# First stage of a decoder block: splitting x tile by tile, and its first products between the tiles

## The diff under test

ScalarE and VectorE now do their steps tile by tile in an interleaved order; TensorE transposes tiles 0 to 2 ahead of the products and tile 3 between the products of tiles 1 and 2 of chunk 0, first half, and waits there for each tile's own split. A tile's two PSUM banks are now t and t + 4, those of its own products, and no longer 2t and 2t + 1. The number and size of the operations stay as they were.

```diff
 ScalarE
-            for t in range(NT):
-                squares(t, s_x[t], 16)
+            def x_split(t):
+                for q in range(2):
+                    act.wait_ge(tp_done, 2 * t + q + 1)
+                    nc.scalar.activation(t_four(0, 4 * q, t), ps[:, t + 4 * q, :].rearrange("p (k c) -> p k c", k=4),
+                                         ACT.Copy).then_inc(thi_done, 1)
+            squares(0, s_x[0], 16)
+            squares(1, s_x[1], 16)
             act.wait_ge(par_tp, 1)
             ...
-            for n in range(2 * NT):
-                if n == 4:
-                    hi1(0)
-                ...
+            x_split(0)
+            squares(2, s_x[2], 16)
+            x_split(1)
+            hi1(0)
+            squares(3, s_x[3], 16)
+            x_split(2)
+            x_split(3)
             for c in range(1, 6):
                 hi1(c)
 VectorE
-            for t in range(NT):
+            def x_norm(t):
                 rms(t, t, 0, sq_done, ms_done, rs_done)
                 normed(xn[:, t, :], t, 0, gbc[:, :]).then_inc(xn_done, 1)
+            def x_lo_split(t):
+                for q in range(2):
+                    dve.wait_ge(thi_done, 2 * t + q + 1)
+                    V.tensor_tensor(t_four(1, 4 * q, t), ps[:, t + 4 * q, :]..., t_four(0, 4 * q, t)...,
+                                    ALU.subtract).then_inc(tlo_done, 1)
+            x_norm(0)
+            x_norm(1)
+            x_lo_split(0)
+            x_norm(2)
+            x_lo_split(1)
+            lo1(0)
+            x_norm(3)
+            x_lo_split(2)
             dve.wait_ge(parr_done, 1)
             V.tensor_tensor(par_lo, ...).then_inc(parlo_done, 1)
-            for n in range(2 * NT):
-                if n == 4:
-                    lo1(0)
-                ...
+            x_lo_split(3)
             for c in range(1, 6):
                 lo1(c)
 TensorE
-            for t in range(NT):
+            def x_transposed(t):
                 pe.wait_ge(xn_done, t + 1)
                 if t == NT - 1:
                     pe.wait_ge(par_in, 2)
-                transposes(xn[:, t, :], t)
-            pe.wait_ge(tlo_done, 2 * NT)
+                for k in range(NK):
+                    i = nc.tensor.transpose(ps[:, t + 4 * (k // 4), (k % 4) * P:(k % 4 + 1) * P],
+                                            xn[:, t, k * P:(k + 1) * P], ident)
+                    if k % 4 == 3:
+                        i.then_inc(tp_done, 1)
+            for t in range(NT - 1):
+                x_transposed(t)
             ...
             for c in range(3):
                 pe.wait_ge(lo_done, c + 1)
                 for a in range(2):
                     for t in range(NT):
+                        if c == 0 and a == 0:
+                            if t == 2:
+                                x_transposed(NT - 1)
+                            pe.wait_ge(tlo_done, 2 * (t + 1))
                         i = att_products(c, a, t, True, True)
                 i.then_inc(used, 1)
```

More of the change, by code:

```diff
@@ L622, in _ @@
             nc.scalar.activation(par_round, par[:, 0:TAPS * NJ], ACT.Copy).then_inc(parr_done, 1)
-            for n in range(2 * NT):
-                if n == 4:
-                    hi1(0)
-                act.wait_ge(tp_done, n + 1)
-                t, k0 = n // 2, 4 * (n % 2)
-                nc.scalar.activation(t_four(0, k0, t), ps[:, n, :].rearrange("p (k c) -> p k c", k=4), ACT.Copy).then_inc(thi_done, 1)
+            x_split(0)
[5 more added lines that the diff above has]
+            x_split(3)
             for c in range(1, 6):
@@ L1018, in _ @@
             dve.wait_ge(s_gbc, 16)
-            for t in range(NT):
+            def x_norm(t):
                 rms(t, t, 0, sq_done, ms_done, rs_done)
                 normed(xn[:, t, :], t, 0, gbc[:, :]).then_inc(xn_done, 1)
+            def x_lo_split(t):
+                for q in range(2):
+                    dve.wait_ge(thi_done, 2 * t + q + 1)
+                    V.tensor_tensor(t_four(1, 4 * q, t), ps[:, t + 4 * q, :].rearrange("p (k c) -> p k c", k=4),
+                                    t_four(0, 4 * q, t).bitcast(F32), ALU.subtract).then_inc(tlo_done, 1)
+            x_norm(0)
[6 more added lines that the diff above has]
+            x_lo_split(2)
             dve.wait_ge(parr_done, 1)
             V.tensor_tensor(par_lo, par[:, 0:TAPS * NJ], par_round.bitcast(F32), ALU.subtract).then_inc(parlo_done, 1)
-            for n in range(2 * NT):
-                if n == 4:
-                    lo1(0)
[L1027 to L1030, removed]
+            x_lo_split(3)
             for c in range(1, 6):
```

## What the kernel has to compute

```python
def rms_norm(x, g):
    xf = x.astype(jnp.float32)
    y = xf * lax.rsqrt(jnp.mean(xf * xf, axis=-1, keepdims=True) + EPS)
    return (y * g.astype(jnp.float32)).astype(x.dtype)

# x: (1, 512, 1024) f32, w_in: (1024, 1924) f32
for i in range(DEPTH):                        # DEPTH = 1
    u = rms_norm(h, g_mix[i]) @ w_in[i]       # the stage that the change touches
    q, k, v, qi, ki, wi, cu = jnp.split(u, IN_SPLITS, axis=-1)
    ...                                       # rope, sparse attention, causal convolution, w_out
    y = moe(rms_norm(h, g_ffn[i]), ...)       # top 4 of 32 experts, 1024 -> 2048 and 1024 -> 1024
    ...                                       # per-layer embedding gate
return rms_norm(h, g_final)
```

## Where the time went without the edit

| what | before |
|---|---|
| time, median of 3 runs | 1608.07 us (1605.29 to 1611.16) |
| the profiled execution | 1608.32 us, its span 1606.5 us |
| mean granted TensorE clock | 0.971 |
| PE busy | 1528.7 us (95% of the span) |
| DVE busy | 1356.5 us (84%) |
| ACT busy | 1054.7 us (66%) |
| chain of waits, share of the span | PE 87%, DVE 6%, DMA 2%, ACT 2%, issue 2% |

### Its profile

The page is one execution under the profiler, slowest core; times in us unless marked ns, Lnnn a source line. Parts: engine busy times, 40 slices in busy tenths (PEclk is TensorE's granted clock), DMA queues, the critical chain, the costliest instruction groups (busy, mean ns, idle before and its releaser), DMA issues.

```text
span 1606.5 us, 21005 instructions
## 1 busy us (share of the span) xinstructions
PE 1528.7 (95%) x7018; PEld 1246.6 (78%) x7018; DVE 1356.5 (84%) x1328; ACT 1054.7 (66%) x976; POOL 308.4 (19%) x262
## 2 busy tenths in 40 slices
PE   5889799989999999999999999999999999999976
PEld 5677687867888888888888888888888888888765
DVE  4498785588999989999999998999999999899855
ACT  4235564427777777777777777777777777777635
POOL 0031001013222232222322223222232222320000
PEclk8989999869999999999999999999999999999989
DMA  6111000448999999999999999999999999999931
GB/s 247 53 53 53 27 1 20 183 182 305 360 351 359 359 355 360 360 359 361 357 349 352 364 357 361 358 366 363 360 360 350 350 370 356 364 365 359 360 115 66
DMA packets 93365, 455.87 MB, mean 284 GB/s; under 512 B 13297, under 2 KB 13961, under 8 KB 60489
## 3 DMA queue, kind: packets, MB, share of 16 engines
q1 hardware_dynamic: 83728, 437.66, 72.7%
q0 software_dynamic: 9216, 16.80, 2.8%
q10 hardware_dynamic: 376, 0.86, 0.2%
HBM read 451.08 MB, written 20.97 MB: 294 GB/s over the span
## 4 chain that ended last, share of the span: by engine, by line
PE 87%; DVE 6%; DMA 2%; ACT 2%; issue 2%; SPq 0%; DVEq 0%; POOLq 0%; ACTq 0%
PE ps L1524 25%; PE ps L1526 25%; PE ps L1528 25%; PE ps L1844 2%; PE ps L1813 2%; PE ps L1784 2%; PE ps L1651 1%; PE ps L1806 1%; PE ps L1678 1%; DVE h L1433 1%; PE ps L1642 1%; PE ps L1583 1%; PE ps L1680 1%; PE ps L1679 1%; DVE work L1101 1%
## 5 line engine op out<-in xcount | busy, mean ns | idle before, releaser
L1012 DVE TENSOR_TENSOR w_lo<-raw_a,w_hi 128x2048 fp32r<-128x2048 f32 (+1 forms) x265 | 606.4, 2304 | 87.5 <-ACT w_hi L606 85.2
L606 ACT ACTIVATE w_hi<-raw_a 128x2048 fp32r<-128x2048 f32 (+1 forms) x269 | 514.2, 1917 | 171.7 <-PE ps L1528 171.6
L1012 DVE TENSOR_TENSOR w_lo<-raw_b,w_hi 128x2048 fp32r<-128x2048 f32 x128 | 292.9, 2289 | 46.1 <-ACT w_hi L606 46.0
L1524 PE MATMUL ps<-w_hi,x_hi 128*128 128x512 f32 x1024 | 287.9, 403 | 0.0
L606 ACT ACTIVATE w_hi<-raw_b 128x2048 fp32r<-128x2048 f32 x128 | 245.2, 1917 | 62.9 <-PE ps L1528 62.9
L1526 PE MATMUL ps<-w_lo,x_hi 128*128 128x512 f32 x1024 | 279.3, 394 | 0.0
L1528 PE MATMUL ps<-w_hi,x_lo 128*128 128x512 f32 x1024 | 279.0, 394 | 0.0
L1526 PEld LDWEIGHTS ps<-w_lo,x_hi 128*128 128x128 f32 x1024 | 192.7, 188 | 45.4
L1528 PEld LDWEIGHTS ps<-w_hi,x_lo 128*128 128x128 f32 x1024 | 192.4, 188 | 45.6
L1524 PEld LDWEIGHTS ps<-w_hi,x_hi 128*128 128x128 f32 x1024 | 186.0, 189 | 36.7
L1524 PE MATMUL ps<-w_hi,a_hi 128*128 128x512 f32 x512 | 161.1, 396 | 2.9 <-issue 2.9
(11 more groups left out here) (251 smaller groups left out, 1839.6 us busy)
## 6 DMA issues: line engine op xcount, KB each, us to landing
raw_a<-in_w_up_dram SPq DMA_DIRECT2D x192, 1024.0 KB, 6.7
raw_b<-in_w_up_dram SPq DMA_DIRECT2D x64, 1024.0 KB, 6.9
raw_b<-in_w_down_dram SPq DMA_DIRECT2D x64, 1024.0 KB, 7.0
raw_a<-in_w_down_dram SPq DMA_DIRECT2D x64, 1024.0 KB, 8.7
raw_a<-in_w_in_dram SPq DMA_DIRECT2D x4, 1024.0 KB, 5.3
raw_a<-in_w_out_dram SPq DMA_DIRECT2D x4, 1024.0 KB, 5.0
raw_a<-in_w_in_dram SPq DMA_DIRECT2D x4, 964.0 KB, 12.7
y<-y_rows SPq DMA_DIRECT2D x3, 1024.0 KB, 10.7
```

The costliest lines, as they stand in the source:

```text
L606: nc.scalar.activation(dst[:, 0:width], raw[:, 0:width], ACT.Copy).then_inc(hi_done, 1)
L1012: V.tensor_tensor(dst[:, 0:width], raw[:, 0:width], high[:, 0:width].bitcast(F32), ALU.subtract).then_inc(lo_done, 1)
L1524: mm(o, l_hi, r, start=start, stop=False)
```

## On the chip

Run time stayed within half a per cent, down by 0.2%.

| what | after | before |
|---|---|---|
| time, median of 17 runs each | 1604.79 us (1601.42 to 1606.46) | 1608.08 us (1603.05 to 1611.16) |
| ratio of the times | 0.998, 95% interval 0.9972 to 0.9988 | |
| span of the profiled execution | 1600.1 us | 1606.5 us |
| first product of the first stage | 19.19 us | 23.43 us |
| ScalarE's first copy behind the stage's 452 columns | 60.39 us | 63.13 us |

The account below looks back on a forecast made before the run. The prediction took VectorE's queue order to bound TensorE's first product. Starting 3.7 us earlier, less near 2 us for tile 3's transposes, with the 2.7 us clock loss staying, gave about 2 us net: 1606.0 us, range 1602.0 to 1610.0.

Parts of the forecast that it names:

- What bounds the start: First stage: VectorE's queue order sets TensorE's first product; TensorE idles 6.4 us until the last tile of x is split.
- The first product: First stage: needs only tiles 0 and 1 and weight chunk 0, so starts at about 19.7 us, 3.7 us earlier.
- one tile's squares: ScalarE's queue: they leave it ahead of weight chunk 0, so VectorE's piece ends near 19.7 instead of 20.98 us.
- What comes back: First products: tile 3's eight transposes now stand between them, costing 1.6 us, near 2 us at half clock.
- That tile 3 would be split while tile 2's products run: First products: tile 3's split should be done during tile 2's products; no size given.
- the next two weight chunks: First stage: weight chunks 1 and 2 are split by about 33 us, ahead of their use.
- The sum: Whole kernel: net gain of about 2 us, giving 1606.0 us; later stages keep their work and shift with it.
- The clock: First products: half-rate loss of some 2.7 us stays, only earlier; if shorter idling keeps the clock up, 1603.4 us.
- The strongest way to be slower: First products: tile 3's transposes and waits keep half clock some 6 us longer and its split is waited for, 1611 us.

## Looking back

### Why the prediction came out right, and which of its terms were off

**Main cause.** TensorE's first product no longer stands behind the splits of x that it doesn't read. Before, it waited 6.4 us for the last split of all four tiles and began at 23.43 us; after, it waits for tiles 0 and 1 and weight chunk 0 and begins at 19.19 us. The stage ends 2.74 us earlier in the profiles (60.39 against 63.13 us), and the median time fell by 3.3 us (1.9 to 4.5 us by the interval). With TensorE's waits alone made one for each tile, and the engines' order left as it was, the stage ended 2.17 us earlier and the time was 1605.95 against 1608.51 us; with the new order alone the stage ended 0.82 us later and the time was unchanged (ratio 0.9998, 0.9988 to 1.0009). So the finer wait is the cause. The new order is worth 0.57 us of stage time on top of it (60.96 to 60.39 us, one profile each), which is less than the timed runs can tell apart. With the new PSUM banks alone the first product came 0.14 us and the stage's end 0.24 us later than before.

**What bounds the start.** The prediction said that the order of VectorE's queue sets the first product. Right: the wait before it ended with a VectorE piece in each kernel that was run. In the kernel after, that piece in turn had waited 0.19 us for ScalarE's half of the same split.

**The first product.** Forecast at 19.7 us, measured at 19.19 us. The direction and mechanism held; the term was 0.5 us short, since VectorE's split of chunk 0 ended 1.85 us earlier, not 1.3 us. ScalarE reached that chunk at 15.12 us, against 16.95 before. The prediction counted one tile's squares, 1.3 us; but before, the last tile held ScalarE from 12.63 to 14.45 us, with a wait of 0.58 us for VectorE and the root behind the squares, and all of these 1.8 us left the queue.

**What comes back.** The first product starts 4.24 us earlier, the stage ends 2.74 us earlier: 1.50 us were given back. The prediction had about 1.6 to 2 us for tile 3's transposes between the products, and no wait for tile 3. The gap between the pairs around the transposes was 1.34 us (24.17 to 25.51 us), with the rise of the clock at 25.28 us inside it. Tile 2 was split by then, as forecast, and the next two weight chunks by 32.4 us (forecast 33), with no wait for them. The wait was there, though: tile 2's three pairs fill 1.3 us from 25.51 us, and tile 3's first came only at 27.24 us, some 0.4 us of delay, since its chain through ScalarE and VectorE (25.27 to 27.20 us) outlasts tile 2's products at 0.44 us a pair. That tile 3 would be split while tile 2's products run was the step that missed. Six slow pairs instead of seven, at 0.36 us each, give 0.4 us back the other way. Together 1.34 + 0.4 - 0.4 is 1.3 us of the 1.50; another 0.1 us is tile 3's first pair, which took 0.54 us behind the wait where a pair takes 0.44.

**The sum.** Forecast 2 us, 1606.0 us; measured 2.74 us in the stage and 1604.79 us. The range of 1602.0 to 1610.0 us held the time of the kernel before as well, 1608.07 us, so that the time fell inside it says little; it is the trace that bears the mechanism out. The two profiled executions differ by 6.4 us, and 3.7 us of that lie behind the stage, in work that the change leaves alone. 0.6 us near 88 us and 1.3 us near 145 us are TensorE's rate behind idle times that both have (0.4 us goes back by 500 us). Some 2 us come behind 1510 us: half of it from a wait for a load of `y` that lasted 9.0 us in one and 8.0 us in the other, half from the rate behind it, which was half for 5.0 us in one and 2.8 us in the other. The kernel with the new banks alone gained 1.0 us on the kernel before at the same place, so about that much need not come from the change; the cause of the rest no run isolates. A claim from the two spans alone would have been twice the gain of the medians.

**The clock.** The prediction took the 2.7 us loss from half-rate products to stay, and gave 1603.4 us if the shorter idle time kept the clock up. The loss stayed: pairs took 0.80 us from 19.19 to 24.17 us. But the reason was another than a fall during the idle time, so the forecast was right here by luck, for another reason than it gave. Before, the last eight weight loads for the transposes, from 15.92 us on, took 0.86 us where the first eight took 1.57 us:

```profile
8.89 1.57 PEld L1534 LDWEIGHTS ps<-cst,reg_a 128*128 128x128 f32 x8 [0.18 <-DVE reg_a L1006]
...
15.92 0.86 PEld L1534 LDWEIGHTS ps<-cst,reg_a 128*128 128x128 f32 x8 [0.27 <-DVE reg_a L1006]
```

So the array had reached its full rate just ahead of the 6.4 us idle time and lost it there; the trace has the rise at 15.59 us and the fall at 19.00 us. After, with gaps of 1.4 and 1.3 us between tiles, it ran the 24 transposes ahead of the products and the first 5 us of products at half rate: there was no full rate to keep. With unused transposes filling the gaps, the rate rose at 12.69 us, survived 1.6 us of idle time, and the stage ended another 2.73 us earlier: 2.24 us in the products of tiles 0 and 1 (4.98 to 2.74 us) and 0.55 us in tile 3's transposes (1.34 to 0.79 us). The half rate of the first products (1.2 GHz where the full rate is 2.4 GHz) thus comes from TensorE's idling between the transposes, shown by doing away with it. The Trainium skill, "TensorE: Matmul & The Clock Gate", section "What's actually happening", has half rate as the array's state at the start, until it has been busy; by that page the transposes at 9 us come out at half rate, as they did here (1.97 us for eight, against 1.09 us from 15.6 us on with the gaps filled).

**The strongest way to be slower.** It had the interrupted products keep the clock down 6 us longer and a wait for tile 3's split, 1611 us in all. The clock did not stay down: it rose at 25.28 us, during tile 3's transposes. The wait did come, at 0.4 us. The 1611 us lie 5 us above the 1606.0 of the sum; 6 us more at half rate are worth 2.7 us by the prediction's own figures, and the other 2.3 us were left to the wait without a row.

### What to carry to other kernels

When an engine waits once for all pieces of an operand, list what its first instruction reads: a wait for just that can bring most of the gain without reordering the engines that feed it (2.17 of 2.74 us here). Reordering the feeders without refining the wait gave nothing, and cost 0.8 us of the stage. In this kernel the overlapped products ran at TensorE's half rate, since the transposes ahead of them came with gaps; filling the gaps was worth as much in the stage as the overlap itself (2.73 us), of which the timed runs showed 1.2 us.

### What the runs showed of the hardware that was not expected

The view of the granted clock is no guide to the start of a kernel. In every profile it says 1.00 from the start up to the first recorded fall, but eight transposes took 1.97 us at first and 1.09 us once the rate was up, and in the kernel after pairs of products took 0.80 us at a shown 1.00, the same 0.80 us as at 0.50 before. The first change that each trace holds is a rise: at 15.59 us in the kernel before, at 25.28 us in the kernel after, at 12.69 us with the gaps filled. The durations fall to the full rate's at just these times, so the array ran at half rate up to the first recorded rise, and the 1.00 ahead of it stands for a missing record. The Trainium skill, "TensorE: Matmul & The Clock Gate", section "Seeing it yourself", warns that the clock's trace events can't be fully trusted. In this case the recorded changes at the start agree with the durations; what misleads is the stretch ahead of the first one.

The same idle time can cost nothing or microseconds. Behind an idle time of 2.08 us at the same place in the attention stage, half rate lasted 0 us in the kernel after, 3.2 us in the kernel before, and some 10 us in the one with extra transposes. Between 140 and 164 us the kernel after gained 1.3 us on the kernel before, and the one with extra transposes lost 2.9 us of its lead. One profile each can't tell whether the change had a part in it; the repeated runs of a kernel spread by 4 to 8 us.
